# Expert loop of a mixture-of-experts layer: two weight chunks per VectorE operation, ring of six split chunks

## Chip, cores and metric

The kernel runs on one core of one Trainium2 chip. The metric is the device time of one execution in microseconds (us), as the median of several runs; a profile of one execution shows where the time goes.

## What is computed

One decoder layer on 512 tokens of width 1024. A mixing part (retention, forgetting attention, memory attention, each with its projections) comes first. Then comes the part that the change touches, a mixture of 16 SwiGLU experts of which each token takes two:

```python
def grouped_moe(h, router_w, router_bias, w_gate, w_up, w_down):
    t = h.reshape(-1, h.shape[-1])                     # 512 x 1024
    scores = jax.nn.sigmoid(t @ router_w)              # 16 experts
    ...                                                # best group of 4, top 2 in it, weights normalised
    for e in range(N_EXPERTS):
        a = jax.nn.silu(t @ w_gate[e]) * (t @ w_up[e]) # 1024 -> 512
        out = out + gates[:, e:e + 1] * (a @ w_down[e])# 512 -> 1024
    return out.reshape(h.shape)
```

All is float32. The kernel gets that precision from TensorE's fp32r type by splitting every operand into a high part (rounded to fp32r) and a low part (what the rounding left), and adding three products: high by high, high by low, low by high.

## The kernel before

The mixing part ends at about 950 us. The router then sorts the 1024 pairs of token and expert into blocks of 128 rows, each block with one expert; with these inputs there are 16 blocks. The rest of the time is the loop over the blocks, and each engine has its own written-out program for it, tied to the others by semaphores.

**Chunks.** A block needs 12 weight chunks of 128x1024 (512 KB each): eight of gate and up, four of down. SyncE loads them into 12 slots `e_raw` of the tensor `big`. For each chunk ScalarE writes the high part (`expert_hi`, an ACTIVATE through the helper line 811, 128x1024), VectorE subtracts it from the raw chunk to get the low part (`expert_lo`, line 1460), and TensorE does six matmuls with it (`use_chunk`, line 758): three products by two halves of 512 columns. Both parts lie in a ring of `E_SPLIT` = 4 slots in `h_split`; chunk k of a block has slot k mod 4. ScalarE may write a slot when TensorE has used the chunk that lay there (`e_used`); TensorE waits for `e_lo`, VectorE for `e_hi`; `e_lo` also frees the raw slot for SyncE's next load.

**Order on TensorE.** An iteration for block b does chunks 0 to 7 of block b (gate and up, into two PSUM banks), then eight transposes of the gathered rows of block b + 1 (line 735), then chunks 8 to 11, which are the down weights of block b - 1, then four transposes of the hidden rows of block b (line 765). The first block has no down chunks ahead of it: it runs chunks 4 to 11 by the ring's count, which are its eight gate and up chunks.

**Order on ScalarE.** High parts of chunks 0 to 3, high part of the hidden rows (`hidden_hi`, after line 765's transposes), high parts of 4 to 10; then the SiLU of the gate (`silu_gate`, which waits for chunk 7 on TensorE), the high part of 11, and `split_rows` (high part of the next block's rows, `o_split`).

**Order on VectorE.** Low parts of chunks 0 to 3; `hidden_lo` (line 1469); `leave_y` (lines 1475 and 1477: block b - 1's result by its gate plus the old output rows); low parts of 4 to 10; `hidden` (line 1465, waits for the SiLU); low part of 11; `rows_lo` (line 1450, low part of the next rows). Engines take their instructions strictly in this order:

```python
for k in range(BLOCK_CHUNKS):
    if k == BLOCK_CHUNKS - 1:
        hidden(b)
    expert_lo(b * BLOCK_CHUNKS, k, k)
    if k == 3:
        hidden_lo(b - 1)
        leave_y(b - 1, b * BLOCK_CHUNKS)
```

**GpSimd** gathers and scatters rows: once a result is ready (`y_ready`) it scatters it to the output in DRAM (line 1605), waits for that, gathers the output rows of the next block (line 1598), and `leave_y` waits for these.

**Before the loop.** TensorE transposes the first rows (line 735) and then does 16 small matmuls for the lanes' gate weights (line 746, semaphore `lane_w_done`). Their operands `lane_hot`, `block_ids` and `block_w` lie in `w_split`, the ring of the mixing part. ScalarE and VectorE split the first four chunks meanwhile.

Of the kernel before, what the change touches and what calls it, by code (L numbers as in the profile page):

```python
# [28 lines left out]
ALU = mybir.AluOpType  # L29
ACT = mybir.ActivationFunctionType  # L30
# [6 lines left out]
KT = D // P  # L37
# [10 lines left out]
BLOCK_CHUNKS = KT + FF // P  # L48
NEG = -1.0e30

RAW, SPLIT = 4, 3
E_SPLIT = 4
FT = FF // P
IDX_COLS = MAX_BLOCKS + 1
AHEAD = 2
# [112 lines left out]
def mixing_and_experts(nc, dram):  # L168
    assert D == 1024 and S == 512 and M == 256
    ctx = ExitStack()  # L170
    with ctx:
# [73 lines left out]
        G_MIX, G_MEM, G_FQ, G_FK, G_MQ, G_MK, B_FF = 0, KT, 2 * KT, 2 * KT + 1, 2 * KT + 2, 2 * KT + 4, 2 * KT + 6  # L245


        ew_split = h_split[:].rearrange("p a k s -> p (a k s)").rearrange("p (a r n) -> p a r n", a=2, r=E_SPLIT)
        o_flat = o_split[:].rearrange("p a k s -> p (a k s)")
        xe_split = o_flat[:, 0:2 * KT * P].rearrange("p (a k s) -> p a k s", a=2, k=KT)  # L250
        he_split = o_flat[:, 2 * KT * P:2 * (KT + FT) * P].rearrange("p (a f s) -> p a f s", a=2, f=FT)
# [233 lines left out]
        def _(pe):  # L485
# [266 lines left out]
            def use_chunk(at, slot, x, kk, depth, first_bank):  # L752

                pe.wait_ge(e_lo, at + (slot + 1))
                whi, wlo = ew_split[:, 0, slot % E_SPLIT, :], ew_split[:, 1, slot % E_SPLIT, :]
                for n, (a, w) in enumerate(((0, whi), (0, wlo), (1, whi))):
                    for half in range(2):
                        last = mm(ps[:, first_bank + half, :], x[:, a, kk, :], w[:, half * 512:(half + 1) * 512],  # L758
                                  start=(kk == 0 and n == 0), stop=(kk == depth - 1 and n == 2))
                last.then_inc(e_used, 1)  # L760
# [32 lines left out]
        def _(act):  # L793
# [10 lines left out]
            def run(out, in_, func, **kw):  # L804
                need = "natural_log_exp_and_others" if func in (ACT.Exp, ACT.Ln) else (
                    None if func not in (ACT.Sigmoid, ACT.Silu) else str(func))
                if need and need != table[0]:
                    table[0] = need
                    if func in (ACT.Exp, ACT.Ln):
                        nc.scalar.preload_act_table_set(need)  # L810
                return nc.scalar.activation(out, in_, func, **kw)  # L811
# [251 lines left out]
            turns = act.value_load(blocks_i[0:1, IDX_COLS:IDX_COLS + 1], min_val=TOP_K * S // P - 1, max_val=MAX_BLOCKS - 1)  # L1063
            n_blocks = turns + 1

            def expert_hi(at, k, slot, landed_value):
                act.wait_ge(e_landed[slot], landed_value)
                act.wait_ge(e_used, at + (k + 1 - E_SPLIT))
                run(ew_split[:, 0, k % E_SPLIT, :], e_raw[slot], ACT.Copy).then_inc(e_hi, 1)

            def silu_gate(b, used):
                act.wait_ge(e_used, used)
# [4 lines left out]
                run(he_split[:, 0, :, :], ps[:, 4, :].rearrange("p (f s) -> p f s", f=FT), ACT.Copy).then_inc(he_hi, 1)  # L1077

            for k in range(FT, BLOCK_CHUNKS):
                if k == FT + E_SPLIT:  # L1080
                    act.wait_ge(xe_turned, 1)
                    split_rows()
                expert_hi(0, k, k - FT, 16)
            silu_gate(0, BLOCK_CHUNKS)
            act.wait_ge(xe_turned, 2)
            split_rows()
# [17 lines left out]
        def _(dve):  # L1104
# [8 lines left out]
            def f(ap):  # L1113
                return ap.bitcast(F32)
# [206 lines left out]
            V = nc.vector  # L1321
# [124 lines left out]
            V.tensor_tensor(block_w[:, 1], w_rows, f(block_w[:, 0]), ALU.subtract).then_inc(lane_w_ready, 1)  # L1446

            def rows_lo():
                for h in range(2):
                    ins = V.tensor_tensor(xe_split[:, 1, 4 * h:4 * h + 4, :], ps[:, 2 + h, :].rearrange("p (k s) -> p k s", k=4),  # L1450
                                          f(xe_split[:, 0, 4 * h:4 * h + 4, :]), ALU.subtract)
                ins.then_inc(xe_lo, 1)


            turns = dve.value_load(blocks_i[0:1, IDX_COLS:IDX_COLS + 1], min_val=TOP_K * S // P - 1, max_val=MAX_BLOCKS - 1)
            n_blocks = turns + 1

            def expert_lo(at, k, slot):
                dve.wait_ge(e_hi, at + (k + 1))
                V.tensor_tensor(ew_split[:, 1, k % E_SPLIT, :], e_raw[slot], f(ew_split[:, 0, k % E_SPLIT, :]),  # L1460
                                ALU.subtract).then_inc(e_lo, 1)

            def hidden(b):
                dve.wait_ge(silu_done, b + 1)
# [7 lines left out]
            def leave_y(b, used):  # L1472
                dve.wait_ge(e_used, used)
                dve.wait_ge(acc_in, b * 16 + 16)
                V.scalar_tensor_tensor(y_rows[:, 0:512], ps[:, 5, :], w_lane[:, bass.ds(b, 1)], acc_rows[:, 0:512],
                                       ALU.mult, ALU.add)
                V.scalar_tensor_tensor(y_rows[:, 512:], ps[:, 6, :], w_lane[:, bass.ds(b, 1)], acc_rows[:, 512:],  # L1477
                                       ALU.mult, ALU.add).then_inc(y_ready, 1)

            for k in range(FT, BLOCK_CHUNKS):  # L1480
                if k == FT + E_SPLIT:
                    dve.wait_ge(xe_hi, 1)
                    rows_lo()
                expert_lo(0, k, k - FT)
# [6 lines left out]
            dve.wait_ge(acc_cleared, 1)  # L1491
            with dve.Fori(0, turns) as turn:
                b = turn + 1
                for k in range(BLOCK_CHUNKS):
                    if k == BLOCK_CHUNKS - 1:
                        hidden(b)
                    expert_lo(b * BLOCK_CHUNKS, k, k)
                    if k == 3:
                        hidden_lo(b - 1)
                        leave_y(b - 1, b * BLOCK_CHUNKS)  # L1500
                dve.wait_ge(xe_hi, b + 2)
                rows_lo()
            for k in range(FT):
                if k == FT - 1:
                    hidden_lo(n_blocks - 1)
                    leave_y(n_blocks - 1, n_blocks * BLOCK_CHUNKS)
                expert_lo(n_blocks * BLOCK_CHUNKS, k, k)
# [210 lines left out]
```

## Time and profile before

| | |
|---|---|
| median of 3 runs | 1283.21 us (1282.12 to 1283.55) |
| the profiled execution | 1282.53 us, span 1280.7 us |
| mean granted TensorE clock | 0.976 |
| TensorE matmul busy | 1205.5 us (94%) |
| VectorE busy | 750.0 us (59%) |
| ScalarE busy | 658.3 us (51%) |

The span runs from the first to the last instruction. Busy shares are means over very different stages. The loop over the experts fills the last quarter, and there both TensorE and VectorE show as nearly always busy. The busy time of a matmul is modelled and matmuls overlap, as neighbouring VectorE operations do by a little.

### The profile page before, as it was taken

Reading aid. Unit: us, or ns where it says so; the run is one execution under the profiler, and the core shown is the slowest. Engines: PE = TensorE matmul, PEld = TensorE weight load, DVE = VectorE, ACT = ScalarE, POOL = GpSimd, SP = SyncE. Lnnn points to the kernel's source line nnn. Section 1 sums busy time; section 2 is a strip of 40 time slices with the busy share of each in tenths; the row PEclk is TensorE's granted clock in tenths of the full one; section 3 lists DMA queues with packets and bytes.
Section 4 is the critical chain, followed back from the end, with each engine's and each line's share of the span. In section 5 each row is a group of like instructions: output and inputs, shape, how many; then the busy total and the mean of one; then the engine's idle time right before and its main releaser. Section 6 shows DMA issues by size and latency. Waiting matters only on the chain.

```text
span 1280.7 us, 16480 instructions
## 1 busy us (share of the span) xinstructions
PE 1205.5 (94%) x5517; PEld 949.1 (74%) x5517; DVE 750.0 (59%) x1076; ACT 658.3 (51%) x988; POOL 318.9 (25%) x274
## 2 busy tenths in 40 slices
PE   5998999989999999999999999999957999999995
PEld 3875666657877787777888787777846888888883
DVE  4345665642322555462546555345366999999994
ACT  4235666673122343444435445632245887888882
POOL 0026555410000343451113443100001322222221
PEclk8998999999999999999999999999977999999997
DMA  5321111112222322222323521124365999999991
GB/s 181 110 87 50 37 47 50 50 50 75 95 94 98 108 74 82 78 89 99 100 97 118 179 82 66 50 66 165 110 262 192 371 394 397 396 397 395 394 379 38
DMA packets 59529, 198.51 MB, mean 155 GB/s; under 512 B 10646, under 2 KB 11414, under 8 KB 59344
## 3 DMA queue, kind: packets, MB, share of 16 engines
q1 hardware_dynamic: 51648, 183.15, 39.8%
q0 software_dynamic: 7680, 14.41, 3.2%
q8 instruction: 35, 0.57, 0.2%
q10 hardware_dynamic: 144, 0.20, 0.0%
q14 instruction: 22, 0.18, 0.0%
HBM read 198.52 MB, written 12.58 MB: 165 GB/s over the span
## 4 chain that ended last, share of the span: by engine, by line
PE 78%; DMA 5%; DVE 5%; ACT 4%; issue 4%; POOL 2%; DVEq 0%; POOLq 0%; ACTq 0%
PE ps L553 39%; PE ps L758 14%; PE ps L546 11%; DMA work<-out_x,out_i 3%; DMA out_x<-work,out_i 2%; ACT work L811 2%; PE ps L640 2%; PE ps L660 1%; PE ps L684 1%; PE ps L671 1%; PE ps L561 1%; DVE h_split L1460 1%; PE ps L708 1%; PE ps L643 1%; PE ps L623 1%
## 5 line engine op out<-in xcount | busy, mean ns | idle before, releaser
L553 PE MATMUL ps<-h_split,w_split 128*128 128x512 f32 x1752 | 445.4, 405 | 3.0 <-DVE big L1171 2.9
L553 PEld LDWEIGHTS ps<-h_split,w_split 128*128 128x128 f32 x1752 | 325.8, 189 | 92.8 <-issue 27.2
L1118 DVE TENSOR_TENSOR w_split<-big,w_split 128x1024 fp32r<-128x1024 f32 x137 | 190.1, 1389 | 196.7 <-ACT w_split L811 195.7
L758 PE MATMUL ps<-h_split,o_split 128*128 128x512 f32 x1152 | 276.3, 398 | 6.3 <-DVE h_split L1460 3.3
L811 ACT ACTIVATE h_split<-big 128x1024 fp32r<-128x1024 f32 (+1 forms) x200 | 208.2, 1044 | 96.7 <-PE ps L758 52.1
L758 PEld LDWEIGHTS ps<-h_split,o_split 128*128 128x128 f32 x1152 | 217.0, 191 | 53.3 <-DVE h_split L1460 5.5
L1460 DVE TENSOR_TENSOR h_split<-big,h_split 128x1024 fp32r<-128x1024 f32 x192 | 224.6, 1221 | 7.4 <-ACT h_split L811 4.7
L811 ACT ACTIVATE w_split<-big 128x1024 fp32r<-128x1024 f32 x137 | 144.1, 1053 | 129.9 <-PE ps L546 68.2
L553 PE MATMUL ps<-o_split,w_split 128*128 128x512 f32 (+1 forms) x768 | 156.8, 363 | 1.1 <-DVE work L1185 0.9
L553 PEld LDWEIGHTS ps<-o_split,w_split 128*128 128x128 f32 x768 | 131.0, 188 | 23.8 <-issue 1.8
L546 PE MATMUL ps<-w_split,h_split 128*128 128x512 f32 x528 | 123.7, 395 | 8.7 <-DVE h_split L1138 7.0
L546 PEld LDWEIGHTS ps<-w_split,h_split 128*128 128x128 f32 x528 | 100.0, 191 | 31.0 <-issue 10.3
L1526 POOL TENSOR_TENSOR work<-work 128x512 f32<-128x512 f32 (+1 forms) x29 | 34.5, 1190 | 325.4 <-ACT work L811 325.4
L811 ACT ACTIVATE work<-ps 128x512 f32<-128x512 f32 (+1 forms) x96 | 51.4, 541 | 121.1 <-PE ps L553 42.6
L811 ACT ACTIVATE big<-ps 128x512 f32<-128x512 f32 (+3 forms) x106 | 48.4, 490 | 55.2 <-PE ps L553 32.7
L811 ACT ACTIVATE work<-work,stat 128x128 f32<-128x128 f32 (+3 forms) x64 | 35.6, 556 | 37.4 <-DVE stat L1270 26.3
L811 ACT ACTIVATE o_split<-ps 128x512 fp32r<-128x512 f32 x66 | 37.2, 592 | 30.8 <-PE ps L660 20.8
L1270 DVE CUSTOM_DVE_ANT_0 work<-ps,work 128x128 f32<-128x128 f32 (+3 forms) x64 | 28.7, 486 | 32.1 <-PE ps L643 32.1
L1605 POOL DMA_INDIRECT out_x<-work,out_i x16 | 17.8, 1114 | 108.0 <-DVE work L1477 108.0
L811 ACT ACTIVATE work<-ps,cst 128x512 f32<-128x512 f32 (+1 forms) x30 | 19.5, 652 | 47.9 <-PE ps L626 21.2
L1283 DVE TENSOR_SCALAR work<-work,stat 128x256 f32<-128x256 f32 (+3 forms) x80 | 42.2, 527 | 2.8
L1185 DVE TENSOR_SCALAR work<-ps,gains 128x512 f32<-128x512 f32 (+1 forms) x32 | 21.7, 678 | 31.7 <-ACT work L811 31.7
(192 smaller groups left out, 1156.5 us busy)
## 6 DMA issues: line engine op xcount, KB each, us to landing
big<-in_experts SPq DMA_DIRECT2D x192, 512.0 KB, 6.0
big<-in_w SPq DMA_DIRECT2D x137, 512.0 KB, 3.3
big<-in_xT SPq DMA_DIRECT2D x4, 512.0 KB, 6.1
big<-in_x SPq DMA_DIRECT2D x1, 2048.0 KB, 7.5
out_x<-big SPq DMA_DIRECT2D x4, 512.0 KB, 4.0
h<-big SPq DMA_DIRECT2D x4, 512.0 KB, 7.0
work<-in_decay POOLq DMA_DIRECT2D x4, 256.0 KB, 3.0
big<-in_memT SPq DMA_DIRECT2D x1, 1024.0 KB, 5.6
```

Source lines behind the costliest of these rows:

```text
L546: last = mm(ps[:, bank, :], x[:, a, 2 * kp + kk, tt * P:(tt + 1) * P], w[:, kk * 512:(kk + 1) * 512], start=(kp == 0 and kk == 0 and n == ...
L553: last = mm(out, w[:, k * P:(k + 1) * P], x[:, a, k, :], start=(k == 0 and n == 0), stop=(k == KT - 1 and n == 2))
L640: mm(ps[:, SCORE + e, 0:P * (r + 1)], fox_q[rows, pair % 2, r * P:(r + 1) * P], fox_k[rows, pair % 2, 0:P * (r + 1)], start=True, stop=False)
L758: last = mm(ps[:, first_bank + half, :], x[:, a, kk, :], w[:, half * 512:(half + 1) * 512], start=(kk == 0 and n == 0), stop=(kk == depth ...
L811: return nc.scalar.activation(out, in_, func, **kw)
L1118: nc.vector.tensor_tensor(w_split[:, 1, c % SPLIT, :], raw[:, c % RAW, :], f(w_split[:, 0, c % SPLIT, :]), ALU.subtract).then_inc(lo_ready, 1)
L1185: nc.vector.tensor_scalar(dst, src, gains[:, g:g + 1], scale, ALU.mult, ALU.mult).then_inc(tile_dve, 1)
L1270: nc.vector.tensor_tensor_reduce(logits[:, j % 2, 0:w], ps[:, SCORE + j % 2, 0:w], mask_w[:, S - w:S], 1.0, 3.0e38, ALU.add, ALU.min, stat ...
L1283: nc.vector.tensor_scalar(buf, buf, stat[:, 4 + n % 2:5 + n % 2], None, ALU.mult).then_inc(prob_scaled, 1)
L1460: V.tensor_tensor(ew_split[:, 1, k % E_SPLIT, :], e_raw[slot], f(ew_split[:, 0, k % E_SPLIT, :]), ALU.subtract).then_inc(e_lo, 1)
L1526: link(tt_(t, v, r, ALU.mult))
L1605: nc.gpsimd.indirect_dma_start(dram["out"], row(out_i[:, 0:1], 0), y_rows, None, bounds_check=S - 1, oob_is_err=False).then_inc(done, 16)
```

## The change

- `E_SPLIT` goes from 4 to 6. The ring is three pairs: two in `h_split`, the third in `w_split[:, a, 0:2, :]`, where the operands of line 746 lie. Chunk k belongs to pair (k mod 6) // 2.
- `expert_lo` handles two chunks: it waits for the high parts of both, subtracts 128x2048 in one operation, and raises `e_lo` by 2. `hidden` comes ahead of the pair 10 and 11.
- ScalarE waits for `lane_w_done` ahead of its first expert chunk, and not for `e_used` for the first six places of the ring. The first rows keep their place after four chunks.
- `rows_lo` and `leave_y` are one operation each in place of two.

```diff
-E_SPLIT = 4
+E_SPLIT = 6
...
+        ew_wide = h_split[:].rearrange("p a k s -> p (a k s)").rearrange("p (a r n) -> p a r n", a=2, r=4)
+        ew_pair = [[ew_wide[:, a, 0:2, :], ew_wide[:, a, 2:4, :], w_split[:, a, 0:2, :]] for a in range(2)]
+
+        def ew_split(a, k):
+            return ew_pair[a][k % E_SPLIT // 2][:, k % 2, :]
...
             def expert_hi(at, k, slot, landed_value):
                 act.wait_ge(e_landed[slot], landed_value)
-                act.wait_ge(e_used, at + (k + 1 - E_SPLIT))
-                run(ew_split[:, 0, k % E_SPLIT, :], e_raw[slot], ACT.Copy).then_inc(e_hi, 1)
+                if at is not first_block or k >= E_SPLIT:
+                    act.wait_ge(e_used, at + (k + 1 - E_SPLIT))
+                run(ew_split(0, k), e_raw[slot], ACT.Copy).then_inc(e_hi, 1)
...
             for k in range(FT, BLOCK_CHUNKS):
-                if k == FT + E_SPLIT:
+                if k == FT:
+                    act.wait_ge(lane_w_done, 1)
+                if k == KT:
                     act.wait_ge(xe_turned, 1)
                     split_rows()
-                expert_hi(0, k, k - FT, 16)
+                expert_hi(first_block, k, k - FT, 16)
...
             def rows_lo():
-                for h in range(2):
-                    ins = V.tensor_tensor(xe_split[:, 1, 4 * h:4 * h + 4, :], ps[:, 2 + h, :].rearrange("p (k s) -> p k s", k=4),
-                                          f(xe_split[:, 0, 4 * h:4 * h + 4, :]), ALU.subtract)
-                ins.then_inc(xe_lo, 1)
+                V.tensor_tensor(xe_split[:, 1], ps[:, 2:4, :].rearrange("p h (k s) -> p (h k) s", k=4), f(xe_split[:, 0]),
+                                ALU.subtract).then_inc(xe_lo, 1)
...
             def expert_lo(at, k, slot):
-                dve.wait_ge(e_hi, at + (k + 1))
-                V.tensor_tensor(ew_split[:, 1, k % E_SPLIT, :], e_raw[slot], f(ew_split[:, 0, k % E_SPLIT, :]),
-                                ALU.subtract).then_inc(e_lo, 1)
+
+                dve.wait_ge(e_hi, at + (k + 2))
+                pair = k % E_SPLIT // 2
+                V.tensor_tensor(ew_pair[1][pair], raw_pair[slot // 2], f(ew_pair[0][pair]), ALU.subtract).then_inc(e_lo, 2)
...
-                V.scalar_tensor_tensor(y_rows[:, 0:512], ps[:, 5, :], w_lane[:, bass.ds(b, 1)], acc_rows[:, 0:512],
-                                       ALU.mult, ALU.add)
-                V.scalar_tensor_tensor(y_rows[:, 512:], ps[:, 6, :], w_lane[:, bass.ds(b, 1)], acc_rows[:, 512:],
+                V.scalar_tensor_tensor(y_rows, ps[:, 5:7, :].rearrange("p h n -> p (h n)"), w_lane[:, bass.ds(b, 1)], acc_rows,
                                        ALU.mult, ALU.add).then_inc(y_ready, 1)
...
-                for k in range(BLOCK_CHUNKS):
-                    if k == BLOCK_CHUNKS - 1:
+                for k in range(0, BLOCK_CHUNKS, 2):
+                    if k == BLOCK_CHUNKS - 2:
                         hidden(b)
                     expert_lo(b * BLOCK_CHUNKS, k, k)
-                    if k == 3:
+                    if k == 2:
                         hidden_lo(b - 1)
                         leave_y(b - 1, b * BLOCK_CHUNKS)
```

## Rows read from the trace of the kernel before

**Rows 1.** The page: busy time by engine, and the granted clock in 40 slices.
```profile
PE 1205.5 (94%) x5517; PEld 949.1 (74%) x5517; DVE 750.0 (59%) x1076; ACT 658.3 (51%) x988; POOL 318.9 (25%) x274
...
PEclk8998999999999999999999999999977999999997
```

**Rows 2.** Windows: PE, PEld, DVE, ACT, POOL busy (instructions), then PEclk, DMA, GB/s.
```profile
300.00:400.00 100.00, 99.12 (x437) 81.78 (x437) 29.57 (x29) 22.20 (x24) 0.00 (x0) 1.00 0.30 98
...
1180.00:1200.00 20.00, 20.00 (x99) 16.71 (x98) 19.86 (x21) 16.86 (x21) 6.50 (x7) 1.00 1.02 395
```

**Rows 3.** Waits from 1060 us on: us in total, times, longest.
```profile
ACT h_split L811 <- PE ps L758: 33.4, 111, 1.2
DVE work L1475 <- DMA work<-out_x,out_i: 10.8, 5, 8.8
```

**Rows 4.** The chain that ended last, in order of time: start, us, what.
```profile
1137.21 1.23 DVE h_split L1460
1138.48 5.74 PE ps L758 x24
...
1186.60 10.94 PE ps L758 x48
1197.54 0.87 PE ps L735 x8
1198.41 5.47 PE ps L758 x24
1203.88 0.44 PE ps L765 x4
```

**Rows 5.** Timeline of a block without stalls: start, us, engine, line, what.
```profile
1188.50 0.69 DVE L1469 TENSOR_TENSOR o_split<-ps,o_split 128x512 fp32r<-128x512 f32 x1
1189.10 0.74 DVE L1475 SCALAR_TENSOR_TENSOR work<-ps,work 128x512 f32<-128x512 f32 x1
...
1189.76 0.74 DVE L1477 SCALAR_TENSOR_TENSOR work<-ps,work 128x512 f32<-128x512 f32 x1
1190.41 8.12 DVE L1460 TENSOR_TENSOR h_split<-big,h_split 128x1024 fp32r<-128x1024 f32 x7
...
1197.57 0.60 ACT L811 ACTIVATE work<-ps 128x512 f32<-128x512 f32 x1 [0.30 <-PE ps L758]
1198.07 1.05 ACT L811 ACTIVATE h_split<-big 128x1024 fp32r<-128x1024 f32 x1
...
1199.15 1.23 DVE L1460 TENSOR_TENSOR h_split<-big,h_split 128x1024 fp32r<-128x1024 f32 x1
...
1200.30 1.28 DVE L1450 TENSOR_TENSOR o_split<-ps,o_split 128x512 fp32r<-128x512 f32 x2
...
1201.49 3.49 DVE L1460 TENSOR_TENSOR h_split<-big,h_split 128x1024 fp32r<-128x1024 f32 x3
```

**Rows 6.** Timeline of the start of the expert stage.
```profile
961.82 3.90 ACT L811 ACTIVATE h_split<-big 128x1024 fp32r<-128x1024 f32 x4 [11.86 <-DVE stat L1435]
...
966.84 3.57 PE L746 MATMUL ps<-w_split 128*128 128x24 f32 x16
...
970.46 12.83 PE L758 MATMUL ps<-h_split,o_split 128*128 128x512 f32 x48
```

**Rows 7.** Timeline from the first block to the second.
```profile
983.33 0.60 ACT L811 ACTIVATE work<-ps 128x512 f32<-128x512 f32 x1 [4.32 <-PE ps L758]
...
985.17 3.89 ACT L811 ACTIVATE h_split<-big 128x1024 fp32r<-128x1024 f32 x4
...
987.79 12.70 PE L758 MATMUL ps<-h_split,o_split 128*128 128x512 f32 x48 [2.37 <-DVE h_split L1460]
...
1000.53 0.60 ACT L811 ACTIVATE work<-ps 128x512 f32<-128x512 f32 x1 [0.30 <-PE ps L758]
```

**Rows 8.** Timeline of the last block and the end.
```profile
1250.69 0.60 ACT L811 ACTIVATE work<-ps 128x512 f32<-128x512 f32 x1 [0.30 <-PE ps L758]
...
1261.03 1.11 POOL L1605 DMA_INDIRECT out_x<-work,out_i  x1 [9.68 <-DVE work L1477]
```

More of the change, by code:

```diff
@@ L245, in mixing_and_experts @@
         G_MIX, G_MEM, G_FQ, G_FK, G_MQ, G_MK, B_FF = 0, KT, 2 * KT, 2 * KT + 1, 2 * KT + 2, 2 * KT + 4, 2 * KT + 6
-        ew_split = h_split[:].rearrange("p a k s -> p (a k s)").rearrange("p (a r n) -> p a r n", a=2, r=E_SPLIT)
+        ew_wide = h_split[:].rearrange("p a k s -> p (a k s)").rearrange("p (a r n) -> p a r n", a=2, r=4)
+        ew_pair = [[ew_wide[:, a, 0:2, :], ew_wide[:, a, 2:4, :], w_split[:, a, 0:2, :]] for a in range(2)]
+        def ew_split(a, k):
+            return ew_pair[a][k % E_SPLIT // 2][:, k % 2, :]
         o_flat = o_split[:].rearrange("p a k s -> p (a k s)")
@@ L754, in use_chunk @@
                 pe.wait_ge(e_lo, at + (slot + 1))
-                whi, wlo = ew_split[:, 0, slot % E_SPLIT, :], ew_split[:, 1, slot % E_SPLIT, :]
+                whi, wlo = ew_split(0, slot), ew_split(1, slot)
                 for n, (a, w) in enumerate(((0, whi), (0, wlo), (1, whi))):
@@ L1064, in _ @@
             n_blocks = turns + 1
+            first_block = 0
             def expert_hi(at, k, slot, landed_value):
                 act.wait_ge(e_landed[slot], landed_value)
-                act.wait_ge(e_used, at + (k + 1 - E_SPLIT))
-                run(ew_split[:, 0, k % E_SPLIT, :], e_raw[slot], ACT.Copy).then_inc(e_hi, 1)
+                if at is not first_block or k >= E_SPLIT:
+                    act.wait_ge(e_used, at + (k + 1 - E_SPLIT))
+                run(ew_split(0, k), e_raw[slot], ACT.Copy).then_inc(e_hi, 1)
             def silu_gate(b, used):
@@ L1448, in rows_lo @@
             def rows_lo():
-                for h in range(2):
-                    ins = V.tensor_tensor(xe_split[:, 1, 4 * h:4 * h + 4, :], ps[:, 2 + h, :].rearrange("p (k s) -> p k s", k=4),
-                                          f(xe_split[:, 0, 4 * h:4 * h + 4, :]), ALU.subtract)
-                ins.then_inc(xe_lo, 1)
+                V.tensor_tensor(xe_split[:, 1], ps[:, 2:4, :].rearrange("p h (k s) -> p (h k) s", k=4), f(xe_split[:, 0]),
+                                ALU.subtract).then_inc(xe_lo, 1)
             turns = dve.value_load(blocks_i[0:1, IDX_COLS:IDX_COLS + 1], min_val=TOP_K * S // P - 1, max_val=MAX_BLOCKS - 1)
             n_blocks = turns + 1
+            raw_pair = [raw[:, 0:2, :], raw[:, 2:4, :]] + [
+                v[:, n * 2048:(n + 1) * 2048].rearrange("p (k n) -> p k n", k=2) for v in (gat, vreg) for n in range(2)]
             def expert_lo(at, k, slot):
-                dve.wait_ge(e_hi, at + (k + 1))
-                V.tensor_tensor(ew_split[:, 1, k % E_SPLIT, :], e_raw[slot], f(ew_split[:, 0, k % E_SPLIT, :]),
-                                ALU.subtract).then_inc(e_lo, 1)
+                dve.wait_ge(e_hi, at + (k + 2))
+                pair = k % E_SPLIT // 2
+                V.tensor_tensor(ew_pair[1][pair], raw_pair[slot // 2], f(ew_pair[0][pair]), ALU.subtract).then_inc(e_lo, 2)
             def hidden(b):
@@ L1474, in leave_y @@
                 dve.wait_ge(acc_in, b * 16 + 16)
-                V.scalar_tensor_tensor(y_rows[:, 0:512], ps[:, 5, :], w_lane[:, bass.ds(b, 1)], acc_rows[:, 0:512],
-                                       ALU.mult, ALU.add)
-                V.scalar_tensor_tensor(y_rows[:, 512:], ps[:, 6, :], w_lane[:, bass.ds(b, 1)], acc_rows[:, 512:],
+                V.scalar_tensor_tensor(y_rows, ps[:, 5:7, :].rearrange("p h n -> p (h n)"), w_lane[:, bass.ds(b, 1)], acc_rows,
                                        ALU.mult, ALU.add).then_inc(y_ready, 1)
-            for k in range(FT, BLOCK_CHUNKS):
-                if k == FT + E_SPLIT:
+            for k in range(FT, BLOCK_CHUNKS, 2):
+                if k == KT:
                     dve.wait_ge(xe_hi, 1)
@@ L1502, in _ @@
                 rows_lo()
-            for k in range(FT):
-                if k == FT - 1:
+            for k in range(0, FT, 2):
+                if k == FT - 2:
                     hidden_lo(n_blocks - 1)
```

## The prediction

> **What bounds the kernel now.** I read the page first. VectorE's share is 59% over the span, but the change lies in the last quarter, so the windows come next. In the loop both TensorE (20.00 of 20 us) and VectorE (19.86) look full [rows 1, 2], and busy time alone cannot say which of them sets the pace. The waits can: ScalarE waits for TensorE to free a ring slot 111 times, 33.4 us in all, while VectorE waits long for one thing only, the gathered output rows (5 times, 10.8 us) [rows 3]. The chain in order of time agrees. In a block without stalls it lies on TensorE from end to end: 10.94 for eight chunks, 0.87 for the row transposes, 5.47 for four chunks, 0.44 for the hidden transposes, 17.72 us in sum [rows 4]. One matmul takes 10.94/48 = 228 ns. That is TensorE's own pace and not VectorE's doing: in the stretch from 300 to 400 us, with VectorE 30% busy, it is 100/437 = 229 ns [rows 2].
>
> So the loop is bound by TensorE, but with how much room? The loop has one hard tie: `hidden` on VectorE waits for the SiLU, which waits for chunk 7. I measure a block from one SiLU start to the next. From 1000.53 to 1250.69 there are 14 blocks, 17.87 us each [rows 7, 8], 0.15 above the 17.72 of a clean one, since some wait for the gathered rows [rows 3].
>
> Now VectorE's way from the SiLU to chunk 4 of the next block, which is the last chunk that it prepares behind `leave_y`. The low part of chunk 11 starts 1.58 after the SiLU's start (1199.15 - 1197.57, since ScalarE writes that chunk's high part behind the SiLU) [rows 5]. Operations in a row start closer together than they last: seven low parts take 8.12, so (8.12 - 1.23)/6 = 1.15 from one to the next. `rows_lo` takes 1.19 (1201.49 - 1200.30), `hidden_lo` 0.60, the two halves of `leave_y` 0.66 and 0.65 [rows 5]. In sum: 1.58 + 1.15 + 1.19 + 4 x 1.15 + 0.60 + 1.31 + 1.23 for chunk 4 = 11.66 us. TensorE gets to chunk 4 by its own work 0.87 + 5.47 + 0.44 + 5.47 = 12.25 after chunk 7 ended, 12.22 after the SiLU's start. VectorE is early by 0.56 us per block. That is all the room there is.
>
> **Wide operations in the loop.** The trace has no 128x2048 operation. Its price from above: two of 1.15, no saving, 2.30 in a row. From below: width costs 1.23 - 0.69 = 0.54 per 512 elements [rows 5], so 4 x 0.54 = 2.16 with all fixed cost gone; a price under this would need a faster rate than any two-input row here has. I take one start plus the added width: 1.15 + 2 x 0.54 = 2.23 in a row, and 1.23 + 1.08 = 2.31 where TensorE waits for the end. By the same rule `rows_lo` becomes 0.60 + 0.54 = 1.14 (1.08 to 1.19) and `leave_y` 0.66 + 0.54 = 1.20 (1.08 to 1.31). Per block VectorE saves 6 x 0.07 + 0.05 + 0.11, some 0.6 us of work. This is worth nothing while TensorE is the bound.
>
> **What the pairs move.** `hidden` now stands ahead of the pair 10 and 11, and that pair also needs the high part of 11, which ScalarE still writes behind the SiLU. So chunk 10, ready before the SiLU until now, falls behind it. At the other end chunk 4 is ready only when 5 is done with it. VectorE's way becomes: 1.58, pair 10-11 2.23, `rows_lo` 1.14, pair 0-1 2.23, pair 2-3 2.23, `hidden_lo` 0.60, `leave_y` 1.20, pair 4-5 2.31, in sum 13.52 us, against 12.22 at which TensorE would want chunk 4. The 0.56 of room has turned into 1.30 of lateness. TensorE follows 0.04 after the low part is done (1138.48 - 1137.21 - 1.23), and four chunks behind such a wait took 5.74 to the transposes, not 5.47 [rows 4]; the SiLU starts 0.03 after chunk 7 (1197.57 - 1197.54) [rows 4, 5]. New period: 13.52 + 0.04 + 5.74 + 0.03 = 19.33 us. The bound has moved to VectorE's order.
>
> The larger ring does not help. ScalarE's high parts come early (high parts 0 to 3 no longer wait for the chunks 8 to 11 of the block before them), but what VectorE waits for is the SiLU, and behind it VectorE is never idle until pair 4-5 is done. On that way TensorE also waits for chunk 10: it is there 0.87 + 2.73 = 3.60 after chunk 7, and the pair ends at 1.58 + 2.31 + 0.03 = 3.92; this wait lies inside the later one and adds nothing. Pairs 6-7 and 8-9 start 2.23 and 4.46 behind pair 4-5, TensorE needs them 2.73 and 6.34 behind it, so they are in time.
>
> 14 blocks x (19.33 - 17.87) = **+20.4 us**. Bounds: all wide operations at their lower price and no refill cost (5.47) give 13.52 - 0.28 - 0.06 - 0.12 = 13.06 and a period of 18.6, so +10; the upper prices give 13.52 + 0.28 + 0.05 + 0.11 = 13.96 and 19.8, so +27.
>
> **Other engines in the loop.** The gather behind `leave_y` is 1.5 us less urgent with the longer period, so its 10.8 us of waits [rows 3] go; they are in the 17.87 already. Raw slots are freed two at a time, the first of a pair about one operation later, for loads that are wanted nearly a block later: no cost, as no row of ScalarE's waits names a load [rows 3].
>
> **The start.** ScalarE's first four high parts ran at 961.82, beside the router's end and the small matmuls of line 746, and TensorE's first chunk came right behind these (966.84 + 3.57 = 970.41, chunk at 970.46) [rows 6]. Now ScalarE waits for `lane_w_done` at 970.4. All that was covered lies bare: four high parts take 3.90, one every 0.95, so the second ends at 972.4 and the fourth at 974.3; pair 4-5 runs 972.4 to 974.7, pair 6-7 to 976.9, `rows_lo`, still third in VectorE's order and needed by the first matmul, to 978.1. TensorE starts at 978.2 in place of 970.5: **+7.7 us** (7 to 9). The second block's loads on SyncE follow `e_lo` and slip as much, as does the block.
>
> **First to second block**, 17.20 us before [rows 7]. The high parts 0 and 1 start 1.84 after the SiLU; the second ends at 3.85, pair 0-1 at 6.2, where TensorE had started 4.46 after the SiLU (987.79). If its 12.70 for eight chunks stay as slow as they were, the block is **+1.8 us** later (1.0 if only pair 4-5 counts, 3 if TensorE is slower still after the longer gap).
>
> **The end.** Behind the last SiLU pair 10-11 delays chunks 10 and 11, the hidden transposes and `hidden_lo`; the result is ready some 0.5 later than now. The scatter and gather that follow are unchanged, and the last `leave_y` saves 0.1: **+0.4 us**.
>
> **Sum**: 1282.53 + 7.7 + 1.8 + 20.4 + 0.4 = 1312.8 us, on the profiled execution's own time. This is 0.7 under the median of the runs, much less than the doubt in the sum, and I leave it at 1312.8.
>
> **Rivals.**
> *Only the start costs.* The ring of six, or a shorter wait behind the SiLU, hides the pairs, and the loop is again TensorE's 17.72: 14 x (17.72 - 17.87) = -2.1, with 7.7 + 1.8 gives 1290. For it: 0.6 us less work per block, two more slots. Against it: it needs 128x2048 at 2.31 - 1.30/4, some 1.98 us, and the rows give 2.16 at least. Chance 0.09.
>
> *Merging pays, because VectorE's work is the bound.* VectorE is 19.86 of 20 us busy [rows 2]. If its busy time counts in full, each of eight merged operations per block saves 1.23 - 2 x 0.54 = 0.15, 1.2 per block, 18 over 15 blocks, less 7.7 and 1.8: 1274 us, faster. It decides from a saving of 0.63 per block on. Against it stand ScalarE's waits for TensorE and a chain without VectorE in it [rows 3, 4]. Chance 0.05. The Trainium skill, "VectorE: DVE Perf Modes" (Rules for kernel authors), tells to keep the number of VectorE operations low, as each pays a fixed cost; by its formula for float32 `tensor_tensor`, (N + 151)/0.96, a merged pair saves 157 ns. By that rule the change is a gain of this size. [...]
>
> *Stalls cool TensorE.* Its second block, after 2.4 us of idling, took 12.70 for what takes 10.94 [rows 4, 7]. If every block's new waits did this, 15 x 1.76 more: 1339. Against it: the wait at 1137 us was as long as the new ones, and the clock stayed at 9 of 10 or more in all slices from 1024 to 1248 us [rows 1]. Chance 0.06.
>
> **Chances.** Forecast 0.80, only the start 0.09, merging pays 0.05, cooling 0.06. The forecast's own bounds are 1282.5 + 10 + 7 + 1 = 1300 and 1282.5 + 27 + 9 + 3 = 1322, and as no other case holds more than 1 in 10, the range stays there, 1300 to 1322. A measurement of this kernel tells 0.2% (2.6 us) from no change. Faster takes the merging case, less a part that ends level: 0.04; within 0.2%: 0.03; slower: 0.93.
>
> **What would show it.** Right: `rows_lo` and pair 0-1 following the SiLU without a gap, TensorE waiting for a low part (the operation that was line 1460) at chunks 10 and 4 of each block, SiLU to SiLU 19.3 us, VectorE idle about 1.5 us per block just before the SiLU, the first chunk at 978, a wide operation of 2.3 us. Wrong: a wide operation well under 2 us, chunk 10's pair starting before the SiLU ends, or a chain that stays on TensorE at 17.7 per block.

## The result and the profile after

| | before | changed |
|---|---|---|
| median of 4 runs | 1283.03 us (1282.12 to 1283.55) | 1318.29 us (1315.93 to 1321.21) |
| the profiled execution | 1282.53 us | 1316.87 us, span 1315.0 us |
| mean granted TensorE clock | 0.976 | 0.973 |

The ratio is 1.0276 (95% interval 1.0262 to 1.0289): the change makes the kernel slower by 35 us, where 30 were forecast, inside the range. Two of the experiments below (e2 and e11) have executions at two levels some 30 us apart; both levels are then given, without a ratio, and the profile is of the slower level, so what the faster executions did stays open.

The page of the changed kernel shows less VectorE work, as meant (738.9 us for 750.0 [rows 1]), and a lower share of TensorE:

```profile
PE 1213.8 (92%) x5517; PEld 946.9 (72%) x5517; DVE 738.9 (56%) x946; ACT 645.9 (49%) x988; POOL 354.4 (27%) x274
...
PEclk8998999999999999999999999999858999999998
```

The granted clock stays at 9 of 10 or more in all slices of the loop behind its first two blocks, so the new waits did not cool TensorE. Line 763 is `use_chunk` now, 751 the small matmuls, 816 ScalarE's helper, 1473 the low part and 1487 `leave_y`. TensorE's waits for a low part (us in total, times, longest, from 1000 us on) have grown. The kernel before had three, of 1.0 us in all:

```profile
PE ps L758 <- DVE h_split L1460: 1.0, 3, 0.6
```

The changed kernel has these, and the waits for gathered rows beside them:

```profile
PE ps L763 <- DVE w_split L1473: 15.0, 29, 2.0
...
DVE work L1487 <- DMA work<-out_x,out_i: 11.0, 4, 8.9
```

29 waits in 15 blocks are two per block but for one, at chunks 10 and 4, both in the ring's third pair. The chain of one undisturbed block, which was all TensorE [rows 4], runs over VectorE (start, us, what):

```profile
1129.13 1.06 ACT w_split L816
1130.35 0.84 issue
...
1132.49 0.61 DVE o_split L1459
...
1133.62 1.37 DVE h_split L1473
...
1135.82 0.99 DVE h_split L1473
...
1138.02 0.64 DVE o_split L1481
...
1139.82 2.29 DVE w_split L1473
1142.15 5.75 PE ps L763 x24
```

It goes from the high part of chunk 11 through pair 10-11, `rows_lo`, two pairs, `hidden_lo`, `leave_y` and pair 4-5 to TensorE's last four gate and up chunks. The timeline of another block gives each step (line 1459 is `rows_lo`, 1481 `hidden_lo`, 1615 the scatter), beside [rows 5]:

```profile
1186.56 0.60 ACT L816 ACTIVATE work<-ps 128x512 f32<-128x512 f32 x1 [3.02 <-PE ps L763]
...
1188.21 2.29 DVE L1473 TENSOR_TENSOR w_split<-big,w_split 128x2048 fp32r<-128x2048 f32 x1 [0.33 <-ACT w_split L816]
...
1190.42 1.22 DVE L1459 TENSOR_TENSOR o_split<-ps,o_split 128x1024 fp32r<-128x1024 f32 x1
...
1191.55 4.48 DVE L1473 TENSOR_TENSOR h_split<-big,h_split 128x2048 fp32r<-128x2048 f32 x2
...
1195.95 0.68 DVE L1481 TENSOR_TENSOR o_split<-ps,o_split 128x512 fp32r<-128x512 f32 x1
...
1196.55 1.27 DVE L1487 SCALAR_TENSOR_TENSOR work<-ps,work 128x1024 f32<-128x1024 f32 x1
1197.74 2.28 DVE L1473 TENSOR_TENSOR w_split<-big,w_split 128x2048 fp32r<-128x2048 f32 x1
1198.73 2.19 POOL L1615 DMA_INDIRECT out_x<-work,out_i  x1 [3.99 <-DVE work L1487]
...
1200.08 2.63 PEld L763 LDWEIGHTS ps<-w_split,o_split 128*128 128x128 f32 x12 [0.87 <-DVE w_split L1473]
...
1205.89 0.60 ACT L816 ACTIVATE work<-ps 128x512 f32<-128x512 f32 x1 [3.04 <-PE ps L763]
```

1.65 to pair 10-11, 2.21 to `rows_lo`, 1.13, two pairs in 4.40, 0.60, 1.19, 2.28 until pair 4-5 has ended, 0.06 to TensorE, 5.81 to the next SiLU: 19.33 us. One row is new and was not in the sum: GpSimd's scatter takes 2.19 us, where all of before took 1.0 to 1.1.

The start, beside [rows 6]: ScalarE's first high part waits until 970.55, TensorE's first chunk comes at 978.34 in place of 970.46.

```profile
970.55 2.00 ACT L816 ACTIVATE w_split<-big 128x1024 fp32r<-128x1024 f32 x2 [20.54 <-PE ps L751]
...
972.65 2.29 DVE L1473 TENSOR_TENSOR w_split<-big,w_split 128x2048 fp32r<-128x2048 f32 x1 [8.64 <-ACT w_split L816]
...
977.06 1.22 DVE L1459 TENSOR_TENSOR o_split<-ps,o_split 128x1024 fp32r<-128x1024 f32 x1
...
978.34 4.39 PE L763 MATMUL ps<-w_split,o_split 128*128 128x512 f32 x12 [7.82 <-DVE o_split L1459]
```

SiLU starts of the first, second and last block, and the last but one scatter, beside [rows 7, 8]:

```profile
990.94 0.60 ACT L816 ACTIVATE work<-ps 128x512 f32<-128x512 f32 x1 [7.05 <-PE ps L763]
...
1010.57 0.60 ACT L816 ACTIVATE work<-ps 128x512 f32<-128x512 f32 x1 [3.02 <-PE ps L763]
...
1283.42 0.60 ACT L816 ACTIVATE work<-ps 128x512 f32<-128x512 f32 x1 [3.02 <-PE ps L763]
...
1294.33 2.18 POOL L1615 DMA_INDIRECT out_x<-work,out_i  x1 [10.37 <-DVE work L1487]
```

| part, us | forecast | measured | from |
|---|---|---|---|
| start | +7.7 | +7.9 | 978.34 - 970.46 |
| first block itself | 0 | -0.3 | 12.60 in place of 12.87 to its SiLU |
| first to second SiLU | +1.8 | +2.4 | 19.63 in place of 17.20 |
| 14 blocks | +20.4 | +22.7 | 272.85 (19.49 each) in place of 250.16 |
| from the last SiLU to the end of the span | +0.4 | +1.6 | 31.58 in place of 30.01 |
| sum | +30.3 | +34.3 | 1316.87 - 1282.53 |

Ten of the 14 blocks take 19.29 to 19.34 us. The other four take 19.44, 19.63, 19.80 and 20.86.

### The profile page after: what moved, and what is told of

It reads as the page before. It is cut to its first block, busy times and chain, and to the rows that moved or that the text cites. A ratio compares the mean times of both kernels' runs of the same rounds, so it can differ in the third digit from the quotient of the medians.

```text
span 1315.0 us, 16353 instructions
## 1 busy us (share of the span) xinstructions
PE 1213.8 (92%) x5517; PEld 946.9 (72%) x5517; DVE 738.9 (56%) x946; ACT 645.9 (49%) x988; POOL 354.4 (27%) x274
## 4 chain that ended last, share of the span: by engine, by line
PE 69%; DVE 8%; issue 8%; DMA 6%; ACT 5%; POOL 3%; DVEq 0%; POOLq 0%; ACTq 0%
PE ps L558 38%; PE ps L551 10%; PE ps L763 7%; DMA out_x<-work,out_i 3%; DMA work<-out_x,out_i 3%; DVE w_split L1473 2%; DVE h_split L1473 2%; ACT work L816 2%; ACT w_split L816 2%; PE ps L645 2%; PE ps L665 1%; PE ps L689 1%; PE ps L676 1%; PE ps L566 1%; PE ps L713 1%
## 5 line engine op out<-in xcount | busy, mean ns | idle before, releaser
L816 ACT ACTIVATE w_split<-big 128x1024 fp32r<-128x1024 f32 x201 | 210.0, 1054 | 172.6 <-PE ps L551 68.3
L763 PE MATMUL ps<-h_split,o_split 128*128 128x512 f32 x768 | 187.7, 397 | 7.0 <-DVE h_split L1473 4.2
L763 PEld LDWEIGHTS ps<-h_split,o_split 128*128 128x128 f32 x768 | 143.4, 190 | 38.1 <-DVE h_split L1473 4.4
L816 ACT ACTIVATE h_split<-big 128x1024 fp32r<-128x1024 f32 (+1 forms) x136 | 131.9, 1033 | 39.5 <-DVE big L1220 32.7
L1473 DVE TENSOR_TENSOR h_split<-big,h_split 128x2048 fp32r<-128x2048 f32 x64 | 143.7, 2282 | 1.4 <-ACT h_split L816 1.4
L763 PE MATMUL ps<-w_split,o_split 128*128 128x512 f32 x384 | 97.9, 404 | 22.9 <-DVE w_split L1473 15.0
L763 PEld LDWEIGHTS ps<-w_split,o_split 128*128 128x128 f32 x384 | 70.8, 191 | 49.2 <-DVE w_split L1473 27.3
L1473 DVE TENSOR_TENSOR w_split<-big,w_split 128x2048 fp32r<-128x2048 f32 x32 | 73.2, 2287 | 17.1 <-ACT w_split L816 17.1
L1615 POOL DMA_INDIRECT out_x<-work,out_i x16 | 33.8, 2115 | 85.8 <-DVE work L1487 85.8
```

Source lines behind the costliest of these rows:

```text
L1473: V.tensor_tensor(ew_pair[1][pair], raw_pair[slot // 2], f(ew_pair[0][pair]), ALU.subtract).then_inc(e_lo, 2)
L1615: nc.gpsimd.indirect_dma_start(dram["out"], row(out_i[:, 0:1], 0), y_rows, None, bounds_check=S - 1, oob_is_err=False).then_inc(done, 16)
```

## The experiments

The theory: the order on VectorE sets the loop, since pairs put more work between the SiLU and chunk 4, and the start pays for the third pair's place. Rivals: wide operations are slow by themselves; the ring or its place costs; GpSimd, whose transfers got slower, sets the pace. The ratios are to the kernel before on the same chip.

**e1: the third pair elsewhere.**

```diff
-        ew_pair = [[..., w_split[:, a, 0:2, :]] for a in range(2)]
+        ew_third = o_split[:].rearrange("p a k s -> p (a k s)")[:, 4096:8192].rearrange("p (a r n) -> p a r n", a=2, r=2)
+        ew_pair = [[..., ew_third[:, a]] for a in range(2)]
...
-                if k == FT:
-                    act.wait_ge(lane_w_done, 1)
```

> The changed kernel with its third pair of the ring in a free part of o_split, so that ScalarE need not wait for lane_w_done. The theory of the start (the wait costs what it laid bare, 7.9 us in the profile): first chunk on TensorE at 970.5 instead of 978.3, loop unchanged at 19.3 to 19.5 us per block, 1310 to 1311 us. The rival (the start is hidden behind the second block's loads, or the third pair's place in w_split slows the loop): either no gain at the start, 1318, or a loop that falls under 19 us per block and a total under 1305.

Measured: 1309.55 us, ratio 1.0204 (1.0179 to 1.0229), 8.7 under the changed kernel; undisturbed blocks at 19.3. The start is worth its 7.9 us: TensorE's first chunk comes 3.42 us behind the start of the small matmuls (966.10 to 969.52) and no longer 11.39 (966.95 to 978.34), 7.97 less. The third pair's place costs the loop nothing.

**e2: one chunk per operation.**

```diff
+            def expert_one(at, k, slot):
+                dve.wait_ge(e_hi, at + (k + 1))
+                V.tensor_tensor(ew_split(1, k), e_raw[slot], f(ew_split(0, k)), ALU.subtract).then_inc(e_lo, 1)
...
-                for k in range(0, BLOCK_CHUNKS, 2):
-                    if k == BLOCK_CHUNKS - 2:
+                for k in range(BLOCK_CHUNKS):
+                    if k == BLOCK_CHUNKS - 1:
                         hidden(b)
-                    expert_lo(b * BLOCK_CHUNKS, k, k)
-                    if k == 2:
+                    expert_one(b * BLOCK_CHUNKS, k, k)
+                    if k == 3:
```

> The changed kernel with one 128x1024 low part per chunk in the old order (hidden ahead of chunk 11, leave_y behind chunk 3); ring of six, the wait for lane_w_done, and the merged rows_lo and leave_y stay. The theory of the order (VectorE's way from the SiLU to chunk 4 sets the period): the way is about 11.5 us again, the loop TensorE's 17.7 to 17.9 per block, and only the start remains, 1289 to 1292 us. The rival (ring or merged operations make the loop slower): it stays over 18.5 per block and the total over 1303. On GpSimd: if wide operations on VectorE are what stretched its indirect scatters to 2.2 us, these fall back to about 1.1.

Measured: three executions at 1339 to 1341 us, one at 1310. A miss, and the one that taught most. Every second block takes 17.69 or 17.70 us, just what the theory says; the blocks between take 24.5 to 26.2, so that the total is the rival's. The timeline of such a block shows why (line 1471 is the low part, 1475 `hidden`, 1485 `leave_y`, 1613 the scatter):

```profile
1148.74 7.94 POOL L1613 DMA_INDIRECT out_x<-work,out_i  x1 [7.46 <-DVE work L1485]
1148.89 1.21 DVE L1471 TENSOR_TENSOR w_split<-big,w_split 128x1024 fp32r<-128x1024 f32 x1
...
1150.03 4.62 DVE L1471 TENSOR_TENSOR h_split<-big,h_split 128x1024 fp32r<-128x1024 f32 x4
...
1154.57 1.22 DVE L1471 TENSOR_TENSOR w_split<-big,w_split 128x1024 fp32r<-128x1024 f32 x1
...
1155.90 0.69 DVE L1475 TENSOR_TENSOR work<-work,ps 128x512 f32<-128x512 f32 x1
...
1170.57 1.28 DVE L1485 SCALAR_TENSOR_TENSOR work<-ps,work 128x1024 f32<-128x1024 f32 x1 [6.22 <-DMA work<-out_x,out_i]
```

VectorE runs low parts without a gap until 1154.57 + 1.22 = 1155.79. GpSimd's scatter, issued at 1148.74, ends 0.89 after the end of that run (1156.68). The next gather starts 7 us late, and `leave_y` waits 6.22 for it. So in these blocks GpSimd's scatter did not get on beside low parts in a row. In the quick blocks it took 1.1 us.

**e3: pairs of narrow operations.**

```diff
-                V.tensor_tensor(ew_pair[1][pair], raw_pair[slot // 2], f(ew_pair[0][pair]), ALU.subtract).then_inc(e_lo, 2)
+                V.tensor_tensor(ew_split(1, k), e_raw[slot], f(ew_split(0, k)), ALU.subtract)
+                V.tensor_tensor(ew_split(1, k + 1), e_raw[slot + 1], f(ew_split(0, k + 1)), ALU.subtract).then_inc(e_lo, 2)
```

> The changed kernel in which each 128x2048 low part is two 128x1024 operations in a row, with the wait for both high parts ahead of them and e_lo raised by 2 behind the second. The theory of the order: the way from the SiLU to chunk 4 is 1.58 + 2.30 + 1.14 + 2.30 + 2.30 + 0.60 + 1.20 + 2.38 = 13.8 us, the period 19.6, so as slow as the changed kernel or slower, 1316 to 1322. The rival (width is the cost: wide operations themselves, or what they do to GpSimd): the loop falls under 18.5 per block, under 1305. GpSimd's scatters tell of themselves: about 1.1 us if width stretched them, 2.2 if it was something else, and with 1.1 the end of the kernel gets about 1 us shorter.

Measured: 1371.53 us, ratio 1.0700 (1.0670 to 1.0730). Every second block takes 19.50 to 19.54 us: without width the pairs cost the same, so the order is the cost. The total missed by 50 us, for the reason of e2: in the blocks between (23.0 to 27.7) the scatter takes 6.8 us. As that hold belongs to these blocks, the quick ones alone carry the comparison.

**e4: narrow ends**, **e5: narrow 10 and 11**, **e6: narrow 4 and 5.** Inside the loop the chunks named get operations of their own; with 10 and 11, `hidden` stands between them again:

```diff
+                for k in range(BLOCK_CHUNKS):
+                    if k == 11: hidden(b)                  # e4, e5; k == 10 in e6
+                    if k in (4, 5, 10, 11): expert_one(b * BLOCK_CHUNKS, k, k)   # e5: (10, 11), e6: (4, 5)
+                    elif k % 2 == 0: expert_lo(b * BLOCK_CHUNKS, k, k)
+                    if k == 3: hidden_lo(b - 1); leave_y(b - 1, b * BLOCK_CHUNKS)
```

> The changed kernel with the chunks 4, 5, 10 and 11 in operations of their own inside the loop (hidden between 10 and 11, as before); the pairs 0-1, 2-3, 6-7 and 8-9 stay wide. The theory of the order: the way is 1.58 + 1.15 + 1.14 + 2.23 + 2.23 + 0.60 + 1.20 + 1.23 = 11.4 us, less than the 12.2 at which TensorE comes, so the loop is TensorE's 17.7 to 17.9 again and the total 1289 to 1293. The rival (wide operations anywhere are enough to slow the loop, two thirds of them remain): more than 18.8 per block and a total over 1306. A loop between, at 18 to 18.6 with VectorE waiting for gathered output rows, would say that GpSimd's stretched transfers are the next bound.

> The changed kernel with only chunks 10 and 11 in operations of their own (hidden between them); all other pairs wide. The theory of the order, with the high part of chunk 1 counted too (it ends 4.5 us after the SiLU's start, as the run with narrow ends showed): pair 0-1 starts at 4.5, then 2.23 + 2.23 + 0.60 + 1.20 + 2.31 = 13.1 us to chunk 4, a period of 18.9 in place of 19.3, total 1310 to 1313. The rival (only the sum of both ends matters, or neither, and the loss is GpSimd's): period unchanged at 19.3 to 19.5.

> The changed kernel with only chunks 4 and 5 in operations of their own; pair 10-11 stays wide with hidden ahead of it. The theory of the order: chunk 4 is ready after 1.58 + 2.23 + 1.14 + 2.23 + 2.23 + 0.60 + 1.20 + 1.23 = 12.4 us, hardly late, but pair 6-7 then ends at 15.8 and chunk 6 is wanted at 15.2, so a period of 18.3 to 18.9, total 1303 to 1312. The rival as for the run with narrow 10 and 11: period unchanged at 19.3 to 19.5. GpSimd's scatters, which start beside chunk 4's operation, take 1.1 us if they wait for the VectorE operation that is running (1.22 us long here, 2.28 in the changed kernel).

| | median, us | ratio | undisturbed block, us | scatter, us |
|---|---|---|---|---|
| changed | 1318.29 | 1.0276 (1.0262 to 1.0289) | 19.3 | 2.19 |
| e5 | 1310.55 | 1.0209 (1.0191 to 1.0228) | 18.8 to 18.9 | 2.19 |
| e6 | 1310.27 | 1.0207 (1.0189 to 1.0226) | 18.8 to 18.9 | 1.1 |
| e4 | 1304.05 | 1.0166 (1.0143 to 1.0189) | 18.4 | 1.1 |

Each end gives back some 0.45 us per block, both together 0.9; e5's and e6's own expectations held. e4's own missed by 11 us: I had forgotten that pair 0-1 also needs the high part of chunk 1, which ScalarE writes behind the SiLU, the high part of 11 and the rows. Its timeline shows TensorE's wait for pair 6-7, and VectorE's for chunk 1:

```profile
1156.73 2.59 PEld L763 LDWEIGHTS ps<-h_split,o_split 128*128 128x128 f32 x12 [0.43 <-DVE h_split L1473]
...
1164.31 4.49 DVE L1473 TENSOR_TENSOR h_split<-big,h_split 128x2048 fp32r<-128x2048 f32 x2 [0.52 <-ACT h_split L816]
```

So the middle pairs cost too, 18.4 for 17.7. The scatter follows the operation it starts beside: 1.1 where chunk 4's is narrow (e4, e6), 2.19 where it is wide.

**e7: the merges alone**, in the kernel before: `rows_lo` and `leave_y` as one operation each.

> The kernel before with nothing but rows_lo and leave_y as one operation each; ring of four, one operation per chunk. The theory (merging saves work that TensorE hides): 1282 to 1284 us, period 17.7 to 17.9, GpSimd's scatters 1.1 us. The rival for the run with one-chunk operations, where every second scatter took 7.9 us: if the merged leave_y is what lets VectorE run on without a pause for GpSimd, scatters of several us show here too and the total is over 1300; if the ring of six is (its high parts are early, so VectorE never waits), they don't.

Measured: 1281.55 us, ratio 0.999 (0.998 to 1.000), scatters 1.0 to 1.1. The merges cost nothing and save nothing that 0.2% can tell.

**e8: a gap for GpSimd**, on e2; **e9:** the same with the third pair elsewhere.

```diff
                     if k == 3:
-                        hidden_lo(b - 1)
                         leave_y(b - 1, b * BLOCK_CHUNKS)
+                    if k == 4:
+                        hidden_lo(b - 1)
```

> The changed kernel with one-chunk operations (as in the run of that name) and one change of order on VectorE: leave_y, low part of chunk 4, then hidden_lo, whose inputs are one from PSUM and one from SBUF, then chunk 5. The theory of the shared way into SBUF (GpSimd's scatter, issued 0.98 us after leave_y's successor starts, cannot go on while VectorE runs operations with two SBUF inputs back to back): hidden_lo lets it through, every scatter takes 1.1 to 1.8 us, the loop is 17.7 to 17.9 throughout and the total 1289 to 1292. The rival (the scatter waits for something else: a full queue, the DMA engines): every second scatter still takes 7 to 8 us and the total stays between 1310 and 1342.

> The run with the gap for GpSimd (one-chunk operations, hidden_lo behind chunk 4), and the ring's third pair in a free part of o_split, so without the wait for lane_w_done. If the start costs 7.9 us by itself and adds to the rest: 1290.8 - 7.9 = 1282 to 1284 us, level with the kernel before. The rival (the start is regained later): 1287 or more.

Measured: e8 1290.77 us, ratio 1.0055 (1.0034 to 1.0075), every scatter 1.0 to 1.1; e9 1282.67 us, ratio 1.000 (0.999 to 1.001). One operation moved takes 20 us off e2's fastest execution and 49 off its median. In e8 the wait has moved to the next transfer, the gather of the rows (line 1591), at a smaller price:

```profile
1156.28 4.63 DVE L1471 TENSOR_TENSOR h_split<-big,h_split 128x1024 fp32r<-128x1024 f32 x4
1157.20 4.61 POOL L1591 DMA_INDIRECT work<-h,row_i  x1 [0.86 <-POOL row_i L1597]
...
1163.57 1.13 POOL L1614 DMA_INDIRECT out_x<-work,out_i  x1 [1.76 <-DVE work L1485]
1163.72 0.69 DVE L1479 TENSOR_TENSOR o_split<-ps,o_split 128x512 fp32r<-128x512 f32 x1
```

It ends at 1161.81, again 0.90 after VectorE's run (1160.91). Blocks take 17.7 to 18.4, not 17.7 to 17.9.

**e10: leave_y ahead of hidden_lo**, on e7, by e8's edit and in the last part too.

> The kernel before (ring of four, one chunk per operation) with merged rows_lo and leave_y, and leave_y ahead of hidden_lo: in the loop hidden_lo stands behind chunk 4, in the last part right behind leave_y. leave_y need not wait for ScalarE's hidden_hi, so the last but one result leaves some 1.2 us earlier, and the chain of scatters and gathers behind it ends the kernel: 1279 to 1281 us, 0.1 to 0.3% under the kernel before. The rival (the end waits for gathers that are not earlier): 1281.5 as with the merges alone.

Measured: 1284.04 us, ratio 1.0005 (0.9996 to 1.0014). A miss: the gather of the rows now falls beside four low parts in a row and takes 3.47 us in most blocks; they take up to 18.8.

**e11: the ring of six alone**, in the kernel before (third pair as in e1; nothing wide, nothing merged).

> The kernel before with nothing but the ring of six (third pair in o_split, no wait for lane_w_done): one chunk per operation, rows_lo and leave_y in two operations each. If the ring of six is what lets VectorE run without a pause, because the high parts are early, GpSimd's scatters or gathers take several us in some blocks and the total is 1285 or more, up to 1335. The rival (it needs the merged leave_y too): all of them 1.0 to 1.9 us and 1282 to 1284 us.

Measured: three executions at 1336 to 1337 us, one at 1307. The ring of six alone does in every second block what e2 showed:

```profile
1141.62 7.94 POOL L1616 DMA_INDIRECT out_x<-work,out_i  x1 [7.65 <-DVE work L1488]
```

**e12: wide, in another order.**

```diff
-                    if k == BLOCK_CHUNKS - 1: silu_gate(b, ...)     # ScalarE: now behind the loop, hidden_hi at k == 5 (was 3)
...
-                    if k == BLOCK_CHUNKS - 2: hidden(b)             # VectorE: now behind pair 10-11
+                    if k == 4: leave_y(b - 1, b * BLOCK_CHUNKS)
+                    if k == 6: hidden_lo(b - 1)
```

> The changed kernel with all its wide operations in another order: on ScalarE the high part of 11 ahead of the SiLU and hidden_hi behind the high part of 5, on VectorE hidden behind pair 10-11, leave_y behind pair 4-5, hidden_lo behind pair 6-7; third pair in o_split. The theory of the order: from the SiLU only hidden, rows_lo and the pairs 0-1, 2-3 and 4-5 stand before chunk 4, ready after 3.9 + 2.23 + 2.23 + 2.31 = 10.6 us against 12.2, so the loop is TensorE's 17.7 to 18.2 with wide operations and the total 1281 to 1289. The rival (wide operations are slow by themselves, or keep GpSimd waiting so that gathers set the period): 18.8 or more per block and over 1296.

Measured: 1307.76 us, ratio 1.0177 (1.0157 to 1.0196). Mixed. Five of 15 blocks take 17.69 or 17.70 us with every low part wide: in another order the pairs cost TensorE nothing there. The others take 18.2 to 24.7, and the total is the rival's, because `leave_y` waits for gathers (1000 to 1275 us):

```profile
DVE work L1485 <- DMA work<-out_x,out_i: 25.9, 10, 6.1
```

No version tried beats the kernel before clearly; e7, e9 and e10 are level with it.

## Why the prediction came out as it did

*The bound before, and its room.* Right. TensorE's 17.7 per block comes back wherever VectorE is in time and GpSimd is not held up (e2, e9, e12), and 0.56 us of room was too little for two longer operations.

*Price of a wide operation.* Right: 2.28 to 2.29 us by itself (2.31), 2.20 to 2.21 in a row (2.23), so a pair in a row costs about 0.07 less than two narrow operations (2.35 - 1.22 = 1.13 from one to the next in e2). In e7 the merges of `rows_lo` and `leave_y` are worth nothing, as work that TensorE hides.

*What the pairs move.* Right in place and size: the way from the SiLU to chunk 4 and round sums to 19.33 in the trace, which is the period forecast. That it agrees to 0.01 is luck: single steps are off by up to 0.07, and the differences cancel. e3 shows that it is the order and not the width, e5 and e6 that either end has its share. Incomplete in one point that did not matter in the sum: for the middle pairs ScalarE's high part of chunk 1 is as late as VectorE (e4).

*The start.* Right (7.9 for 7.7); e1, and e9 against e8 (8.1 us), give it back.

*First to second block.* Too low by 0.6, inside the bounds given: the first eight chunks behind the longer gap take 13.31 us (997.24 to the row transposes in the chain) and not 12.70.

*Other engines in the loop.* Wrong, and the main miss. The step said that the waits for gathered rows "go" as the period grows. They stayed: 11.0 us from 1000 us on, for 11.1 before. Most of this lies in the last `leave_y`, behind the last block (8.9, and 8.8 of the 10.8 of [rows 3]), where a longer period gives no slack; the loop has 2.1 us, for 2.3 before. The step took the transfers to be as long as before, and wide operations stretched them: scatters from 1.1 to 2.2 us, many gathers to between 2.2 and 3.1. A scatter ends 0.9 us after the VectorE operation that it meets. Before, that was the first low part of seven, which by its 1.22 us ends at 1191.63 [rows 5], and the scatter ended at 1192.52:

```profile
1191.40 1.12 POOL L1605 DMA_INDIRECT out_x<-work,out_i  x1 [6.81 <-DVE work L1477]
```

After, it is pair 4-5, which ends at 1200.02, and the scatter at 1200.92. The 14 blocks miss the forecast by 2.3 us, nearly all of it in the three in which `leave_y` waits (0.42, 1.45 and 0.24 us). Ahead of the longest of these waits not only the scatter is stretched, but also GpSimd's copy of the row numbers, beside pair 10-11, 1.84 us where most take 0.18:

```profile
1100.64 2.19 POOL L1615 DMA_INDIRECT out_x<-work,out_i  x1 [4.50 <-DVE work L1487]
1109.91 1.84 POOL L1605 COPY out_i<-rows_i 128x1 int32 x1 [7.08 <-DMA out_x<-work,out_i]
```

In each of the three the stretch on the way, some 1.1 of the scatter and 1.35 to 1.66 behind it, is longer than the wait. That the stretch is the cause is argued from this and not shown by a run: how long a scatter takes to land varies too (waits for it of 1.9 to 7.1 us), and in e6, with scatters of 1.1, `leave_y` still waits 2.9 us in the loop, behind gathers of 2.7.

*The end.* +1.6 for +0.4, by the same stretch: the last but one scatter starts 10.91 after the SiLU (10.34 before, so the +0.5 of the forecast held), and takes 2.18 for 1.11, beside pair 2-3. In e3, where that pair is two narrow operations, it takes 1.11, and the end is 30.45 us in place of 31.58.

*The rivals.* "Only the start costs" and "merging pays" are out by the period and by e7. Cooling is out by the clock, 1.00 from 1012 to 1284 us. One reason that the prediction gave against it does not hold, though: the wait at 1137 us [rows 4] left TensorE idle for 0.17 us, the new ones for 0.41 to 2.00. Longer waits did lower the clock: in e2's slow blocks TensorE stands some 5 us for chunk 4, and their granted clock is 0.87 or 0.93, with 1.00 in the quick ones. Behind one such wait, of 5.55 us, the next 12 matmuls take 4.35 us in place of 2.88. A rival that was not on the list would have been the larger danger: GpSimd held up beside low parts in a row. Had the low parts stayed narrow under the ring of six, the loss would have been 27 to 58 us (e2), mostly by that cause, and not the 8 us that the start alone costs (e8).

The Trainium skill, "SBUF — State Buffer" (Who interferes with whom, and Summary: rules for kernel authors), says that a VectorE instruction with two inputs in SBUF contends with a GpSimd instruction that reads SBUF, the later one waiting until the first has finished. The trace agrees for one operation (the 0.9 us above), and in e8, where a `hidden_lo` with one input in PSUM follows, every scatter gets through. The measurement differs in length: in e2 and e11 the scatter waited for the low part that ran and six more in a row, 7.9 us, and not for the first alone.

What stays open is when GpSimd gets in between two such operations. In the kernel before it got in beside low parts in a row [rows 5]; in e2, e3 and e11 it did so in the loop only in the blocks in which `leave_y` had waited just before. But the ring of six and that wait do not decide it: in e4 and e6, also with a ring of six, it got in between the low parts of chunks 4 and 5 in every block of the loop, and in most of them `leave_y` had not waited:

```profile
1170.51 2.35 DVE L1477 TENSOR_TENSOR w_split<-big,w_split 128x1024 fp32r<-128x1024 f32 x2
1171.49 1.12 POOL L1622 DMA_INDIRECT out_x<-work,out_i  x1 [6.90 <-DVE work L1491]
```

Nor does the spacing: the two low parts beside the scatter take 2.35 us together here, in the kernel before and in both kinds of block of e2. Nor does it help to say that VectorE's next operation is ready earlier in the slow blocks: the high part of chunk 5 is written 1.9 us before the scatter in a slow block of e2, but 8.0 in a quick one and 2.2 to 3.1 in e4 and e6. As a low part with two SBUF inputs let the scatter in there too, e8 shows that its order frees it, but not that the input in PSUM is why.

## What to carry to other kernels

Before making an operation wider, find the wait that its engine cannot pass, and sum everything that then stands between it and the first consumer: an operation for two chunks is late for the first and needs the second. A larger buffer does not help behind such a wait, and it can hurt elsewhere: the ring of six alone cost 24 to 54 us through GpSimd (e11). Count GpSimd's indirect transfers as work that VectorE's operations can hold up, look at their lengths in the trace, and try another order there, as e8 did; it can move the hold to the next transfer.

## What the runs showed of the hardware

GpSimd's issue of an indirect transfer takes 1.0 to 1.1 us when nothing is in its way, 2.2 when it meets a 128x2048 VectorE subtraction of two SBUF operands, and up to 7.9 us beside seven of 128x1024 without a pause (e2, e11); the scatters that VectorE held ended some 0.9 us after its operation or run. A larger ring between ScalarE, VectorE and TensorE made a kernel 24 to 54 us slower in this way (e11). The changed kernel's two waits per block, of 0.41 to 2.00 us, left the granted clock at 1.00; behind waits of some 5 us in every second block it was 0.87 or 0.93 in those blocks (e2).
